# Two PSUM banks in one ScalarE instruction, and a convolution tap made from the SBUF copy, in a hybrid convolution and LRU layer

**Profile.** One profiled execution on the slowest core, in us unless ns is written; L12 is line 12 of the kernel. 1 busy time (PEld: TensorE's weight loads), 2 busy tenths in 40 slices (PEclk: granted clock), 3 DMA queues, 4 the chain that ended last, 5 costly groups with the idle time before them and its releaser, 6 DMA issues.

```text
span 984.4 us, 15924 instructions; the slowest of 8 cores (981.8 to 984.4 us)
## 1 busy us (share of the span) xinstructions
PE 957.3 (97%) x4420; PEld 430.7 (44%) x4420; DVE 758.6 (77%) x771; ACT 761.5 (77%) x1047; POOL 137.2 (14%) x280
## 2 busy tenths in 40 slices
PE   5999999999999999999999999999999999999997
PEld 2434444444444444444444444444444444444443
DVE  4598898898877878877878877878877777777643
ACT  5699999999778778878778877778777878877521
POOL 3111111111111111111111111111010000100010
PEclk9999999999999999999999999999999999999999
DMA  8887666677355664455564465554334454330442
GB/s 217 143 150 139 118 126 126 127 146 148 86 112 111 135 139 100 109 118 105 129 139 106 104 123 99 127 118 92 73 83 87 107 108 87 77 79 17 129 153 104
DMA packets 47318, 113.14 MB, mean 115 GB/s; under 512 B 28161, under 2 KB 28289, under 8 KB 43394
## 3 DMA queue, kind: packets, MB, share of 16 engines
q0 software_dynamic: 7344, 54.79, 33.3%
q1 hardware_dynamic: 39314, 57.16, 19.3%
q10 hardware_dynamic: 576, 0.17, 0.1%
HBM read 143.83 MB, written 16.78 MB: 163 GB/s over the span
## 4 chain that ended last, share of the span: by engine, by line
PE 85%; ACT 4%; DVE 4%; issue 3%; DMA 2%; SPq 1%; POOL 0%; ACTq 0%; DVEq 0%; POOLq 0%
PE ps L409 57%; PE ps L472 22%; PE ps L430 3%; DVE cB L789 2%; DMA Y<-x 2%; PE ps L441 2%; PE ps L436 1%; ACT l L636 1%; ACT lUH L647 1%; ACT l L573 1%; DVE cA L775 1%; ACT l L583 1%; DVE cB L795 1%; SPq L221 0%; ACT cY L642 0%
## 5 line engine op out<-in xcount | busy, mean ns | idle before, releaser
L409 PE MATMUL ps<-xnT,wbuf 128*128 128x512 bf16 x3072 | 682.5, 380 | 1.4 <-DVE xnT L878 1.1
L409 PEld LDWEIGHTS ps<-xnT,wbuf 128*128 128x128 bf16 x3072 | 299.5, 98 | 365.4 <-issue 10.3
L472 PE MATMUL ps<-wout,Y 128*128 128x512 bf16 x1024 | 229.0, 379 | 0.0
L472 PEld LDWEIGHTS ps<-wout,Y 128*128 128x128 bf16 x1024 | 100.1, 98 | 120.8 <-issue 0.6
L760 DVE SCALAR_TENSOR_TENSOR l<-l,PAR,l 128x1024 f32<-128x1024 f32 x96 | 123.0, 1281 | 14.0 <-ACT l L583 7.6
L886 DVE TENSOR_TENSOR xr<-ps,xr 128x512 f32<-128x512 f32 x56 | 38.5, 690 | 89.3 <-PE ps L472 89.3
L664 ACT ACTIVATE l<-ps,epsb 128x512 f32<-128x512 f32 x64 | 40.5, 683 | 72.1 <-PE ps L441 72.1
L789 DVE SCALAR_TENSOR_TENSOR cB<-cA,PAR,cB 128x1024 f32<-128x1024 f32 x64 | 82.2, 1284 | 12.5 <-POOL cA L328 8.9
L306 POOL TENSOR_TENSOR sto<-sto,mhalf 128x1 f32<-128x1 f32 x32 | 33.1, 1033 | 367.3 <-DVE sto L858 367.3
L840 DVE TENSOR_TENSOR_SCAN l<-l,HS 128x1024 f32<-128x1024 f32 x32 | 75.2, 2351 | 7.2 <-DVE l L832 7.2
L826 DVE SCALAR_TENSOR_TENSOR l<-l,l 128x1024 f32<-128x1024 f32 x32 | 39.2, 1226 | 41.5 <-ACT l L618 41.5
(11 more groups left out here) (74 smaller groups left out, 1013.5 us busy)
## 6 DMA issues: line engine op xcount, KB each, us to landing
wbuf<-w_in_r POOLq DMA_DIRECT2D x30, 1536.0 KB, 13.9
xin<-x SPq DMA_DIRECT2D x28, 512.0 KB, 4.1
xr<-x SPq DMA_DIRECT2D x28, 512.0 KB, 13.4
out<-xr SPq DMA_DIRECT2D x28, 512.0 KB, 3.0
Y<-x SPq DMA_DIRECT2D x8, 512.0 KB, 10.2
wout<-w_out_r POOLq DMA_DIRECT2D x8, 512.0 KB, 15.1
wbuf<-w_in_r POOLq DMA_DIRECT2D x12, 256.0 KB, 12.8
out<-xin SPq DMA_DIRECT2D x4, 512.0 KB, 2.8
```

Source lines behind the costliest of these rows:

```text
L409: last = h.matmul(b, lhsT=wbuf[s][:, kk, k, :], rhs=xnT[m % 2][:, k, half(i)], start=(k == 0), stop=(k == NK - 1))
L472: last = h.matmul(bank[b], lhsT=y_block(m, t, c), rhs=wout[:, c, half(i)], start=(c == 0), stop=(c == 15))
```

**Timings so far.**

| | before |
|---|---|
| median of 3 runs | 985.84 us (984.11 to 985.84) |
| profiled execution: time, span of its slowest core | 985.44 us, 984.4 us |
| PE (matmul) busy | 957.3 us, 97% |
| DVE busy | 758.6 us, 77% |
| ACT busy | 761.5 us, 77% |
| granted TensorE clock, mean of a core | 0.997 to 0.999 of full speed |
| tap of X on ACT, L583, 128x512, x64 | 46.3 us, 776 ns each |
| tanh of R, L610, and of I, L618, 128x512, x64 each | 704 and 702 ns each |
| logarithms of the norms, L654 and L664, 128x512, x64 each | 687 and 683 ns each |

**Computes.**

```python
def short_conv_mixer(b_gate, c_gate, x_in, conv_w):
    return b_gate * causal_depthwise_conv(c_gate * x_in, conv_w)

def rg_lru_mixer(x_in, conv_w, conv_b, w_a, b_a, w_i, b_i, lam):
    u = causal_depthwise_conv(x_in, conv_w) + conv_b          # width 4
    uh = u.reshape(bsz, s, N_LRU_HEADS, LRU_HEAD_DIM)
    r = jax.nn.sigmoid(jnp.einsum('bshd,hde->bshe', uh, w_a).reshape(bsz, s, d) + b_a)
    i = jax.nn.sigmoid(jnp.einsum('bshd,hde->bshe', uh, w_i).reshape(bsz, s, d) + b_i)
    log_a = RG_LRU_C * r.astype(jnp.float32) * jax.nn.log_sigmoid(lam.astype(jnp.float32))
    a = jnp.exp(log_a)
    mult = jnp.sqrt(-jnp.expm1(2.0 * log_a))
    drive = mult * (i * u).astype(jnp.float32)
    _, h = lax.associative_scan(_lru_combine, (a, drive), axis=1)   # h = a*h_prev + drive
    return h.astype(x_in.dtype)

def reference(x, ln_g, w_in, ...):
    xn = rms_norm(h, ln_g)
    proj = jnp.einsum('bsd,de->bse', xn, w_in)
    b_gate, c_gate, x_conv, g_conv, x_lru, g_lru = jnp.split(proj, splits, axis=-1)
    y_conv = short_conv_mixer(b_gate, c_gate, x_conv, conv_w)
    y_conv = headwise_rms_norm(y_conv, N_CONV_HEADS, conv_out_g) * jax.nn.silu(g_conv)
    y_lru = rg_lru_mixer(x_lru, lru_conv_w, lru_conv_b, w_a, b_a, w_i, b_i, lam)
    y_lru = headwise_rms_norm(y_lru, N_LRU_HEADS, lru_out_g) * jax.nn.silu(g_lru)
    y = jnp.concatenate([y_conv, y_lru], axis=-1)
    h = h + jnp.einsum('bse,ed->bsd', y, w_out)
    return rms_norm(h, final_g)
```

**Modification.** The two tanh of a unit (R, I) and the logarithm of the LRU norm read both PSUM banks of their pair, 128x1024, in one instruction where they were two of 128x512; so does the logarithm of the convolution's norm where its two banks are neighbours (in the other units it stays two). The tanh of R, whose second half stood behind the `in` square, now stands whole where its first half stood. From unit 1 on the LRU's own tap is one instruction of 128x1024 that reads the copy `l1` in SBUF, where it was two that read the PSUM banks of X; it waits for both copies, and TensorE no longer waits for it before it writes to these banks.

```diff
+    def both(kind, u):
+        b = abank(kind, 2 * u)
+        return ps[:, b:b + 2, :].rearrange("p b t -> p (b t)") if b < 7 else None
...
-            if kb == "X":
-                h.wait_ge(a_X, n)
-            h.wait_ge({"X": a_U, "XC": a_XC, "CC": v_CX, "GL": a_SL, "GC": a_SC, "BB": v_Y}[kb], n)
+            if kb == "X" and ub == 0:
+                h.wait_ge(a_U, n)
+            h.wait_ge({"X": a_X, "XC": a_XC, "CC": v_CX, "GL": a_SL, "GC": a_SC, "BB": v_Y}[kb], n)
...
+    def tap_x_wide(h, u):
+
+        j = u % 8
+        h.wait_ge(a_X, 2 * u + 2)
+        if u >= 2:
             h.wait_ge(a_H2, u - 1)
             h.wait_ge(v_HM, u - 1)
             h.wait_ge(p_HS, u - 1)
-        h.activation(out=l2[u % 2][:, half(i)], in_=pbank(u, "X", i), func=AF.Identity, scale=PW(j, P_LW + 3),
-                     bias=PW(j, P_LB)).then_inc(a_U, 1)
+        h.activation(out=l2[u % 2][:], in_=l1[:, 3:TS + 3], func=AF.Identity, scale=PW(j, P_LW + 3),
+                     bias=PW(j, P_LB)).then_inc(a_U, 2)
...
-    def tanh_r(h, u, i):
-        n = 2 * u + i
-        h.wait_ge(e_R, n + 1)
-        if u >= 1 and i == 0:
+    def tanh_r(h, u):
+        h.wait_ge(e_R, 2 * u + 2)
+        if u >= 1:
             h.wait_ge(v_H, u)
-        h.activation(out=l3[:, half(i)], in_=bank[abank("R", n)], func=AF.Tanh, scale=0.5,
-                     bias=PW(u % 8, P_BAH)).then_inc(a_TR, 1)
+        h.activation(out=l3[:], in_=both("R", u), func=AF.Tanh, scale=0.5, bias=PW(u % 8, P_BAH)).then_inc(a_TR, 2)
...
+    def ln_c(h, u):
+        h.wait_ge(v_CV, 3 * u + 3)
+        if both("NC", u) is not None:
+            h.wait_ge(e_NC, 2 * u + 2)
+            h.activation(out=cA[:, 0:TS], in_=both("NC", u), func=AF.Ln, scale=1.0 / 128, bias=epsb[:]).then_inc(a_LC, 2)
+            return
+        for i in range(2):
+            h.wait_ge(e_NC, 2 * u + i + 1)
+            h.activation(out=cA[:, half(i)], in_=bank[abank("NC", 2 * u + i)], func=AF.Ln, scale=1.0 / 128,
+                         bias=epsb[:]).then_inc(a_LC, 1)
...
+    def ln_l(h, u):
+        h.wait_ge(e_NL, 2 * u + 2)
+        h.activation(out=l4[:], in_=both("NL", u), func=AF.Ln, scale=1.0 / 64, bias=epsb[:]).then_inc(a_LL, 2)
...
             if u < NU:
                 copy_x(h, u, 0)
                 copy_x(h, u, 1)
-                tap_x(h, u, 0)
-                tap_x(h, u, 1)
+                tap_x_wide(h, u)
             if 1 <= u <= NU:
                 sq_h(h, u - 1)
-                ln_c(h, u - 1, 0)
-                ln_c(h, u - 1, 1)
+                ln_c(h, u - 1)
                 exp_c(h, u - 1)
-                ln_l(h, u - 1, 0)
-                ln_l(h, u - 1, 1)
+                ln_l(h, u - 1)
...
             silu_c(h, u, 0)
-            tanh_r(h, u, 0)
+            tanh_r(h, u)
             silu_l(h, u, 1)
-            tanh_i(h, u, 0)
-            tanh_i(h, u, 1)
+            tanh_i(h, u)
             copy_xc(h, u, 1)
             if u + 9 < NG:
                 square_row(h, "in", u + 9)
-            tanh_r(h, u, 1)
             silu_c(h, u, 1)
             mult(h, u)
             decay(h, u)
```

More of the change, by code:

```diff
@@ L578, in tap_x @@
         h.wait_ge(e_proj["X"], 2 * u + i + 1)
-        if u >= 2 and i == 0:
+        h.activation(out=l2[u % 2][:, half(i)], in_=pbank(u, "X", i), func=AF.Identity, scale=PW(j, P_LW + 3),
+                     bias=PW(j, P_LB)).then_inc(a_U, 1)
+    def tap_x_wide(h, u):
+        j = u % 8
+        h.wait_ge(a_X, 2 * u + 2)
+        if u >= 2:
             h.wait_ge(a_H2, u - 1)
@@ L603, in silu_c, with tanh_i @@
         h.activation(out=cSG[u % 2][:, half(i)], in_=pbank(u, "GC", i), func=AF.Silu).then_inc(a_SC, 1)
-    def tanh_r(h, u, i):
-        n = 2 * u + i
-        h.wait_ge(e_R, n + 1)
-        if u >= 1 and i == 0:
+    def tanh_r(h, u):
+        h.wait_ge(e_R, 2 * u + 2)
+        if u >= 1:
             h.wait_ge(v_H, u)
-        h.activation(out=l3[:, half(i)], in_=bank[abank("R", n)], func=AF.Tanh, scale=0.5,
-                     bias=PW(u % 8, P_BAH)).then_inc(a_TR, 1)
[L613 to L616, removed]
+        h.activation(out=l3[:], in_=both("R", u), func=AF.Tanh, scale=0.5, bias=PW(u % 8, P_BAH)).then_inc(a_TR, 2)
+    def tanh_i(h, u):
+        h.wait_ge(e_I, 2 * u + 2)
+        if u >= 1:
             h.wait_ge(v_NL, u)
-        h.activation(out=l4[:, half(i)], in_=bank[abank("I", n)], func=AF.Tanh, scale=0.5,
-                     bias=PW(u % 8, P_BIH)).then_inc(a_TI, 1)
+        h.activation(out=l4[:], in_=both("I", u), func=AF.Tanh, scale=0.5, bias=PW(u % 8, P_BIH)).then_inc(a_TI, 2)
     def mult(h, u):
```

**Predicted.** TensorE was taken to bound the middle, and a loop through TensorE and ScalarE units 1 to 8. The loop gains nothing (8 times 0.02 us), other savings are swallowed: no change, 985.2 us, 8 in 10 between 982.5 and 988.0.

**Outcome.** The edit hardly moved the run time (+0.32%).

| | before | after |
|---|---|---|
| median of 17 runs each | 985.77 us | 987.61 us |
| ratio, 95% interval | | 1.0032 (1.0026 to 1.0039), 3.1 us slower |
| ACT busy | 761.5 us | 740.4 us |
| DVE busy | 758.6 us | 758.5 us |
| steps of TensorE from unit to unit, units 10 to 31 | 29.353 us | 29.458 us |

The ratio leaves out runs that the chip disturbed, so it is not the quotient of the two medians. ScalarE is relieved by 21 us and the kernel is slower. A step is the distance between the first weight loads of the gates of two neighbouring units; each core's mean over the units named is taken, and the table has the median of the 8 cores. The steps of the late units are regular: each of the 21 is 29.35 us before and 29.45 to 29.47 us after.

The account below looks back on a forecast made before the run.

Parts of the forecast that it names:

- The step that failed: From about 230 us until the projections end TensorE has no gap, so the change can act only in units 1 to 8.
- what the moved tanh delays on VectorE: VectorE's drive chain starts some 0.05 to 0.45 us later; 0.46 us of idle time before the multiply can absorb it.
- The wide tap: Units 1 to 8, ScalarE's loop into the square of h: tap starts 0.09 us after the copies; 8 times 0.02 us.
- The work that the wide logarithms and tanh save on ScalarE: At most 0.25 us each, ahead of ScalarE's wait for GC, which swallows it.
- The rival that the prediction named: Drive chain's slack fails; scan and gates slip 0.4 us in each of 8 units; 988.5 us; chance of slower 0.19.

**Why the prediction was wrong.**

It forecast no change, 985.2 us; the kernel took 987.61 us, inside the range of 982.5 to 988.0, and is 0.32% slower.

- The main cause: the change puts the whole tanh of R, on ScalarE, in front of the SiLU of the second GL half. That SiLU is the last reader of the PSUM bank into which TensorE's projection 8 (the second half of CC) writes, and it now ends 0.5 us later beside the gates' loads, where there was some 0.2 us to spare. TensorE's load comes 0.29 us late and 0.105 us of each unit from 10 to 31 is lost. From the gates of unit 9 to TensorE's last load that makes 721.85 - 719.45 = 2.40 us of the 3.1 us. In units 2 to 8 the same load is 0.30 us late, and that costs another 0.8 us up to the gates of unit 9 (213.80 us, and 213.00 with the SiLU ahead), which savings elsewhere in the change pay back in part. With the SiLU put ahead of the wide tanh and all else kept, the lateness is gone, the step is that of before (29.353 us), and the kernel takes 0.9990 of before (0.9980 to 0.9999).
- The step that failed: from a TensorE that is busy for 30.00 of 30.00 us in the middle the prediction took that "the change can act only in units 1 to 8". That holds for time saved on ScalarE, not for time moved. A full TensorE has no slack to gain, but it can still be made to wait, by any reader that frees its next bank later. The prediction followed what the moved tanh delays on VectorE and left out the instruction right behind it on ScalarE, though the new place of the tanh was in the diff. The trace of the kernel before had what was needed to see it: the SiLU ending at 523.57 us, the load due at 523.89 us.
- It was not the reads of two banks. With no read of two banks anywhere and only the second half of the tanh of R moved up behind the first, the kernel took 7.7 us more than before (1.0078), more than the change itself. The Trainium skill, PSUM — Partial Sum Buffer, Summary: rules for kernel authors, says that PSUM is read beside a running matmul from another bank, guarded by bank. The trace agrees: with the SiLU first the wide reads stand beside matmuls at the undisturbed 29.353 us a unit.
- The wide tap: right that it gains nothing in units 1 to 8, mis-sized as a term. It was to start 0.09 us behind the copies and cost 0.02 us a unit; it started 0.26 us behind them, and the square of h came 0.19 us later. (The sum also let the next instruction start 0.09 us before the end of the one ahead, where the rows that it cites show 0.11 and 0.12.) With the tap put back to two halves the step of units 2 to 8 fell by 0.139 us, and the time from the gates of unit 0 to those of unit 9 by 1.0 us; with the SiLU in front of the tanh the same tap was worth only 0.03 us a step.
- The work that the wide logarithms and tanh save on ScalarE, which the prediction let ScalarE's wait for the GC projection swallow: right in the main. ScalarE lost 21 us of busy time, and its waits for the GC projection ahead of the SiLU of GC grew by 11.8 us (39.8 us before, 51.6 after). A part did come through in the early units, which the prediction had denied: with the SiLU in front of the tanh and the tap back in halves, the wide tanh and logarithms kept, the kernel took 0.9987 of before (0.9978 to 0.9996), with 0.86 us saved between the gates of units 0 and 9. Of that, 0.71 us is there already with only the tap put back and the SiLU left late, so it is not the SiLU's place that gives most of it. The likely way is the copy of XC, which stands behind the logarithms on ScalarE and frees the bank of projection 6: before, the first load of that projection is 0.17 us late on average over units 2 to 8, and in every kernel with the wide logarithms it is on time. That lateness is read from the traces; no run tried the logarithms alone.
- The rival that the prediction named, the scan and the gates slipping because the drive chain starts later, did not happen: in the unit looked at, VectorE's multiply waits for ScalarE 0.47 us after and 0.46 before, and with the SiLU put ahead of the wide tanh, which leaves the drive chain at least as late, nothing is lost. It gave the right sign for a wrong reason. (Its 8 times 0.4 us on 985.2 make 988.4 us, not 988.5.)
- From the gates of unit 0 on the traces account for 2.7 us (0.30 up to the gates of unit 9, 2.40 behind them) of the 3.1 us; what is left, 0.4 us, is not assigned.

**What to carry to other kernels.**

When an instruction moves or grows on an engine with time to spare, list what stands right behind it there and which buffer each of those frees, and compare its end with the time at which the full engine wants that buffer. An engine that is off the path is free to save time and not free to be late: readers that free a bank come first, work that only feeds a slack chain behind them. A busy share of 100% doesn't prove that an engine kept its pace; compare the distance between two like instructions, here the weight loads, unit by unit.

**What the runs showed of the hardware.**

- A weight load stands about 0.21 us ahead of its matmul (520.98 and 521.19 us in the changed kernel), and a load that was 0.29 us late cost about 0.105 us a unit; one that was 0.37 us late cost 0.19 us. The Trainium skill, TensorE: Matmul & The Clock Gate, Architectural detail: the array is 16× 32×32, not 1× 128×128, says that TensorE's queue can pull weight loads ahead of matmuls in flight. The trace agrees. The two losses show what was forgiven, 0.186 us in both cases, close to the lead.
- A tap that reads what two copies on the same engine have just written started 0.26 us after their end, while the logarithm that reads the exponential before it starts 0.09 us after its end (120.36 to 120.45 us in the kernel before). Why the two differ was not tried.
- From the end of ScalarE's read of a bank to the weight load that waited for it went 0.12 us (522.88 to 523.00).
